# Queries', keys' and values' projections as seven products of half-size blocks instead of eight

**Profiler page.** How to read it: one execution, slowest core, us unless ns; L and a number is a source line. 1 busy time by engine, 2 the same in 40 slices (tenths; PEclk the granted TensorE clock), 3 DMA queues, 4 the chain that set the end, 5 groups by cost and what they waited for, 6 DMA issues and landing times.

```text
span 1092.8 us, 10613 instructions
## 1 busy us (share of the span) xinstructions
PE 998.8 (91%) x3533; PEld 553.8 (51%) x3533; DVE 646.3 (59%) x1497; ACT 451.3 (41%) x1165; POOL 305.5 (28%) x307
## 2 busy tenths in 40 slices
PE   8999999999999998999899797998888987877878
PEld 7887458544686475644464353555433432222324
DVE  4516265305453489787776676767557668667443
ACT  1133245211354247554644544345344354344333
POOL 3000000001000034344436354553434334443330
PEclk9999999999999999999999999999999999999999
DMA  8436433244627369999999999999999999999990
GB/s 325 148 134 231 154 113 118 77 154 173 231 87 273 132 256 423 420 422 421 421 421 420 422 421 421 420 420 422 418 421 422 421 422 420 421 420 422 413 405 27
DMA packets 46823, 347.26 MB, mean 318 GB/s; under 512 B 5072, under 2 KB 6480, under 8 KB 9264
## 3 DMA queue, kind: packets, MB, share of 16 engines
q0 software_dynamic: 37584, 269.89, 59.6%
q1 hardware_dynamic: 9184, 76.69, 18.5%
HBM read 345.25 MB, written 1.05 MB: 317 GB/s over the span
## 4 chain that ended last, share of the span: by engine, by line
PE 56%; DMA 30%; DVE 7%; ACT 5%; issue 2%; SPq 0%; POOL 0%; DVEq 0%; ACTq 0%
DMA xc_rg<-in_peer_uv,small 20%; PE pp L1138 16%; PE pp L650 8%; PE pp L686 5%; DMA spare<-in_peer_uv,small 5%; PE pp L682 4%; PE pp L668 3%; DMA tail<-in_peer_uv,small 3%; PE pp L811 3%; PE pp L789 3%; PE pp L831 3%; PE pp L1028 2%; PE pa L1093 2%; PE pp L1250 1%; DMA sm<-in_peer_uv,small 1%
## 5 line engine op out<-in xcount | busy, mean ns | idle before, releaser
L1595 ACT ACTIVATE small<-small 128x1 f32<-128x1 f32 x256 | 51.6, 202 | 321.6 <-DVE small L2308 320.6
L1609 ACT ACTIVATE diag<-ident,small 128x128 f32<-128x128 f32 x256 | 102.8, 402 | 8.4
L1138 PE MATMUL pp<-gl,diag 128*128 128x512 f32 x128 | 63.6, 620 | 20.3 <-ACT diag L1609 20.3
L1601 ACT ACTIVATE small<-small 128x1 f32<-128x1 f32 x256 | 75.4, 294 | 9.3
L1138 PE MATMUL pp<-tail,diag 128*128 128x512 f32 x128 | 63.3, 618 | 11.9 <-ACT diag L1609 11.9
L1138 PE MATMUL pp<-sm,diag 128*128 128x512 f32 x128 | 63.5, 618 | 10.9 <-ACT diag L1609 10.9
L1138 PE MATMUL pp<-ig,diag 128*128 128x512 f32 x128 | 63.3, 618 | 9.8 <-ACT diag L1609 9.7
L1138 PE MATMUL pp<-xc_rg,diag 128*128 128x512 f32 x128 | 62.9, 615 | 10.0 <-ACT diag L1609 10.0
L1138 PE MATMUL pp<-kT,diag 128*128 128x512 f32 x128 | 61.7, 604 | 9.2 <-ACT diag L1609 9.2
L1138 PE MATMUL pp<-spare,diag 128*128 128x512 f32 x128 | 61.7, 605 | 8.7 <-ACT diag L1609 8.7
L650 PE MATMUL pp<-hT,ring 128*128 128x256 f32 x320 | 69.6, 379 | 0.0
(11 more groups left out here) (493 smaller groups left out, 1894.3 us busy)
## 6 DMA issues: line engine op xcount, KB each, us to landing
ring<-in_wall SPq DMA_DIRECT2D x31, 2048.0 KB, 7.8
ring<-in_wall SPq DMA_DIRECT2D x3, 512.0 KB, 9.0
ring<-in_wall SPq DMA_DIRECT2D x1, 1280.0 KB
xs<-in_x SPq DMA_DIRECT2D x2, 512.0 KB, 3.7
post_g<-in_rows POOLq DMA_DIRECT2D x2, 512.0 KB, 7.6
tail<-in_wall SPq DMA_DIRECT2D x1, 1024.0 KB, 11.0
kT<-in_wall SPq DMA_DIRECT2D x1, 1024.0 KB, 13.0
lt<-in_sub_keys SPq DMA_DIRECT2D x1, 1024.0 KB, 7.5
```

What stands on the lines that cost most here:

```text
L1138: return nc.tensor.matmul(acc[t][:, c, :], diag[:, n * P:(n + 1) * P], rows_uv[page_of(g)][:, D + c * HALF:D + (c + 1) * HALF], start=Fals ...
L1595: nc.scalar.activation(acts[:, at:at + BATCH], dots[:, at:at + BATCH], ACT.Gelu_apprx_tanh)\
L1601: ins = nc.scalar.activation(wk[:, g % LAG:g % LAG + 1], acts[:, g % LAG:g % LAG + 1], ACT.Copy, scale=probs[:, g:g + 1])
L1609: nc.scalar.activation(diag[:, n * P:(n + 1) * P], ident[:, :], ACT.Copy, scale=wk[:, g % LAG:g % LAG + 1]).then_inc(s["diag_made"], 1)
```

**Starting point.**

| what | us |
|---|---|
| median of three executions | 1091.61 (1091.18 to 1094.55) |
| the profiled execution's own time | 1094.63 |
| span of the profiled execution | 1092.8 |
| TensorE busy in the span | 998.8 (91%) |
| VectorE busy | 646.3 (59%) |
| ScalarE busy | 451.3 (41%) |
| one ScalarE operation 128x256 out of PSUM (L1345) | 0.49 |
| one VectorE operation 128x256 (L1778) | 0.41 |

**Reference program.**

```python
SEQ, D_MODEL = 256, 1024
h = rmsnorm(x, pre_norm_g)                          # 256 x 1024
proj = jnp.einsum('bsd,de->bse', h, w_in)           # w_in: 1024 x 6144
q, k, v, g_attn, x_lru, g_lru = jnp.split(proj, SPLIT_POINTS, axis=-1)   # 1024 columns each
o = diff_attention(q, k, v, lam)                    # 8 heads, two softmaxes each
y_attn = rmsnorm(o, subln_g) * (1 - lam_init) * jax.nn.silu(g_attn)
xc = causal_depthwise_conv(x_lru, conv_w, conv_b)
y_lru = rg_lru(xc, w_r, b_r, w_i, b_i, lru_lambda) * jax.nn.silu(g_lru)
x = x + rmsnorm(concatenate([y_attn, y_lru]) @ w_out, post_norm_g)
# then the second block: two mixers, and a feed-forward over 128 gathered experts per token
```

**Change tried.** The six units q0, q1, k0, k1, v0 and v1 are each made from seven products of blocks of 512 inputs, 128 tokens and 256 outputs. VectorE makes four sums of tokens once, four sums of weights for each unit (one in place in the ring), and joins the parts at the end. ScalarE copies each of the seven parts out of PSUM in place of one copy per unit; two products are added to what a bank holds after that has been copied. The multiplication of `ig` by `lt` moves from behind the first attention scores to before them. Left out below: the list of semaphores, some of which are merged, a wait on the ones replaced by one on the identity, and three renamed waits.

```diff
@@ -424,6 +427,20 @@
         def score_sbuf(t):
             n = P * (t + 1)
             return sm[:, :].rearrange("p (c h n) -> p c h n", c=2, h=GRP)[:, :, :, 0:n]
+
+        token_sums = [a.rearrange("p (k n) -> p k n", n=P) for a in
+                      (early[:, 0:HALF], early[:, HALF:D], diag[:, :], nq[:, 2 * D:2 * D + HALF])]
+
+        def weight_sums(n):
+
+            blocks = (spare[:, 0:D], spare[:, D:2 * D], spare[:, 2 * D:3 * D]) if n % 2 == 0 \
+                else (spare[:, 3 * D:4 * D], nq[:, 0:D], nq[:, D:2 * D])
+            return [b.rearrange("p (k n) -> p k n", k=4) for b in blocks]
+
+        def parts_of(n):
+
+            home = (sm, tail)[n % 2]
+            return [home[:, i * SEQ:(i + 1) * SEQ] for i in range(7)]
 
...
@@ -617,7 +634,9 @@
 
             def begin_output():
 
-                if outs[0] >= 2:
+                if outs[0] == OUT_AT["ga0"]:
+                    pe.wait_ge(s["part_copied"], 7 * (len(SEVEN) - 1) + 5)
+                elif outs[0] >= 2:
                     pe.wait_ge(s["proj_moved"], outs[0] - 1)
                 buf = pp[:, outs[0] % 2]
                 outs[0] += 1
...
@@ -668,6 +687,53 @@
                         ins = nc.tensor.matmul(buf[:, t, 0:width], h3[:, k, t * P:(t + 1) * P], w[:, k, 0:width],
                                                start=(k == 0), stop=(k == KC - 1))
                 return ins
+
+            def seven_products(name):
+
+                n = SEVEN.index(name)
+                w, (t1, t2, t4) = take_unit(name), weight_sums(n)
+                outs[0] += 1
+                banks = pp[:, :, :, 0:SEQ].rearrange("p a b n -> p (a b) n")
+                s1, s2, s3, s4 = token_sums
+                first, second = slice(0, P), slice(P, 2 * P)
+                top, bottom, left, right = slice(0, 4), slice(4, 8), slice(0, SEQ), slice(SEQ, 2 * SEQ)
+
+                def product(bank, tokens, weights, start=False):
+
+                    out = banks[:, bank, :]
+                    for k in range(4):
+                        if name in ("v0", "v1"):
+                            ins = nc.tensor.matmul(out, tokens[:, k, :], weights[:, k, :],
+                                                   start=start and k == 0, stop=(k == 3), skip_group_check=True)
+                            continue
+                        for c in range(2):
+                            ins = nc.tensor.matmul(out[:, c * P:(c + 1) * P], weights[:, k, c * P:(c + 1) * P],
+                                                   tokens[:, k, :], start=start and (k, c) == (0, 0), stop=(k == 3),
+                                                   skip_group_check=True)
+                    return ins
+
+                if n == 0:
+                    pe.wait_ge(s["proj_moved"], OUT_AT["xl0"] + 1)
+                else:
+                    pe.wait_ge(s["part_copied"], 7 * (n - 1) + 5)
+                product(0, h3[:, top, first], w[:, top, left], True).then_inc(s["product_made"], 1)
+                product(1, h3[:, bottom, first], w[:, bottom, left], True).then_inc(s["product_made"], 1)
+                pe.wait_ge(s["tokens_summed"], 4)
+                pe.wait_ge(s["weights_summed"], 4 * n + 2)
+                if n == 0:
+                    pe.wait_ge(s["proj_moved"], OUT_AT["xl1"] + 1)
+                else:
+                    pe.wait_ge(s["part_copied"], 7 * (n - 1) + 7)
+                product(2, s3, w[:, top, right], True).then_inc(s["product_made"], 1)
+                product(3, s1, t1, True).then_inc(s["product_made"], 1)
+                pe.wait_ge(s["weights_summed"], 4 * n + 3)
+                pe.wait_ge(s["part_copied"], 7 * n + 1)
+                product(0, s2, t2).then_inc(s["product_made"], 1)
+                pe.wait_ge(s["weights_summed"], 4 * n + 4)
+                pe.wait_ge(s["part_copied"], 7 * n + 3)
+                product(2, h3[:, bottom, second], t4).then_inc(s["product_made"], 1)
+                pe.wait_ge(s["part_copied"], 7 * n + 4)
+                return product(3, s4, w[:, bottom, right])
 
             def project(name, between):
 
@@ -750,25 +816,27 @@
             turn_raw(1, 0).then_inc(s["raw_turned"], 1)
             turn_raw(0, 1).then_inc(s["turned"], 1)
             turn_raw(1, 1).then_inc(s["turned"], 1)
-            for name in ("xl0", "xl1", "q0", "q1"):
+            for name in ("xl0", "xl1"):
                 if name == "xl1":
                     pe.wait_ge(s["normed"], NT)
                 done(feature_major(name), name)
+            for name in ("q0", "q1"):
+                done(seven_products(name), name)
 
             w = take_unit("lru").rearrange("p k n -> p (k n)")
             pe.wait_ge(s["conv_done"], 1)
             for n in range(KC):
                 ins = nc.tensor.matmul(pa8[:, n, :], w[:, n * P:(n + 1) * P], xc3[:, n, :], start=True, stop=True)
             ins.then_inc(s["rgate_full"], 1)
-            done(feature_major("k0"), "k0")
+            done(seven_products("k0"), "k0")
             pe.wait_ge(s["rgate_moved"], 1)
             for n in range(KC):
                 ins = nc.tensor.matmul(pa8[:, n, :], w[:, D + n * P:D + (n + 1) * P], xc3[:, n, :],
                                        start=True, stop=True)
             ins.then_inc(s["unit_used"], 1)
-            done(feature_major("k1"), "k1")
+            done(seven_products("k1"), "k1")
             for name in ("v0", "v1"):
-                done(token_major(name), name)
+                done(seven_products(name), name)
             project("ga0", {0: lambda: scores(0), 5: lambda: turn_weights(0), 6: lambda: values(0)})
             project("ga1", {0: lambda: scores(1)})
...
@@ -1338,26 +1404,46 @@
 
             nc.scalar.activation(small[:, 2:4], small[:, 0:2], ACT.Exp)
             nc.scalar.activation(small[:, 16:24], small[:, 8:16], ACT.Exp, scale=-1.0).then_inc(s["lambda_exps"], 1)
-            for c in range(2):
-                move(f"q{c}", qT[:, c * D:(c + 1) * D].rearrange("p (a n) -> p a n", a=2))
+            def part(name, i):
+
+                n = SEVEN.index(name)
+                if i == 0 and n >= 2:
+                    act.wait_ge(s["proj_moved"], OUT_AT[SEVEN[n - 2]] + 1)
+                if i < 6:
+                    act.wait_ge(s["product_made"], 6 * n + i + 1)
+                else:
+                    act.wait_ge(s["unit_used"], UNIT_AT[name] + 1)
+                bank = pp[:, :, :, 0:SEQ].rearrange("p a b n -> p (a b) n")[:, (0, 1, 2, 3, 0, 2, 3)[i], :]
+                nc.scalar.activation(parts_of(n)[i], bank, ACT.Copy).then_inc(s["part_copied"], 1)
+
+            for name in ("q0", "q1"):
+                for i in range(7):
+                    part(name, i)
             act.wait_ge(s["rgate_full"], 1)
             for n in range(KC):
                 ins = nc.scalar.activation(rg3[:, n, :], pa8[:, n, :], ACT.Sigmoid, bias=col("b_r", n))
             ins.then_inc(s["rgate_moved"], 1)
 
+            for i in range(3):
+                part("k0", i)
             act.wait_ge(s["decay_log"], 1)
             nc.scalar.activation(lt[:, :], rg[:, :], ACT.Tanh).then_inc(s["tanh_made"], 1)
+            part("k0", 3)
+            part("k0", 4)
             step(nc.scalar.activation(xl[:, 0:KC * SEQ], rg[:, :], ACT.Exp, scale=-1.0))
-            move("k0", kT[:, 0:D].rearrange("p (a n) -> p a n", a=2))
+            for i in range(5, 7):
+                part("k0", i)
             act.wait_ge(s["unit_used"], UNIT_AT["lru"] + 1)
             for n in range(KC):
                 ins = nc.scalar.activation(ig3[:, n, :], pa8[:, n, :], ACT.Sigmoid, bias=col("b_i", n))
             ins.then_inc(s["igate_moved"], 1)
-            move("k1", kT[:, D:2 * D].rearrange("p (a n) -> p a n", a=2))
+            for i in range(7):
+                part("k1", i)
             act.wait_ge(s["mult_sq"], 1)
             nc.scalar.activation(lt[:, :], lt[:, :], ACT.Sqrt, scale=2.0).then_inc(s["mult_made"], 1)
-            for c in range(2):
-                move(f"v{c}", v3[:, :, c * HALF:(c + 1) * HALF])
+            for name in ("v0", "v1"):
+                for i in range(7):
+                    part(name, i)
 
             def exps(a):
...
@@ -1750,6 +1836,64 @@
             V.tensor_tensor(h3, raw3, factors.unsqueeze(1).broadcast_to([P, KC, SEQ]), ALU.mult).then_inc(s["normed"], NT)
             counts["normed"] = NT
             dve.wait_ge(s["normed"], NT)
+            s1, s2, s3, s4 = token_sums
+            step(V.tensor_tensor(s1, h3[:, 0:4, P:2 * P], h3[:, 4:8, P:2 * P], ALU.add), "tokens_summed")
+            V.tensor_tensor(s3, h3[:, 0:4, 0:P], h3[:, 0:4, P:2 * P], ALU.subtract).then_inc(s["tokens_summed"], 1)
+            counts["tokens_summed"] += 1
+            step(V.tensor_tensor(s2, s1, h3[:, 0:4, 0:P], ALU.subtract), "tokens_summed")
+            V.tensor_tensor(s4, h3[:, 4:8, 0:P], s2, ALU.subtract).then_inc(s["tokens_summed"], 1)
+
+            def sum_weights(name):
+
+
+                n = SEVEN.index(name)
```

(86 more changed lines are left out.)

**Effect.** Change in run time: -0.48%.

The changed kernel took 1087.27 us (median; 1087.10 to 1087.62), the kernel before 1092.93 us in the same comparison (1091.18 to 1095.15). The ratio is 0.9952 with an interval of 0.9942 to 0.9962: 5.2 us less, 4.2 to 6.3 us. (The two medians lie 5.7 us apart, within the interval.)

What follows compares the result with a forecast made beforehand. The prediction took TensorE to bound the first block's projections: about 9.5 us won, less a 3.4 us wait and 1 us of small waits, gives about 5 us less, so 1086.6 us, range 1083.0 to 1091.5.

Steps and rivals of the forecast that it cites:

- TensorE alone sets the pace of the stretch: In the first block's projections, TensorE is busy 15.00 of every 15 us, so only matmul time counts.
- 8.7 to 10.2 us are won, 9.5 in the middle: Matmul time saved in the projections: 5.4 to 6.9 us from four queries' and keys' units, 3.3 us from two values' units.
- The values' 3.3 us: Time that the two values' units, v0 and v1, were to give back together: 3.3 us.
- The sums fit for q0 to k1 and not for v0: VectorE's sums and ScalarE's copies are ready ahead of use for q0 to k1; at v0 TensorE waits about 3.4 us.
- That wait costs only its own length: At v0, the wait enters the forecast as about 3.4 us, with no further loss counted behind it.
- 1 us of small waits at 42 product boundaries: Across the projections' product boundaries, small waits may cost another 1 us in all.
- The sum of about 5 us: Net gain in the first block's projections: about 9.5 - 3.4 - 1 = 5 us.
- The won time carries to the end: Behind the projections TensorE stays on the chain, so the gain of about 5 us reaches the kernel's end.
- The strongest way to the other side: Bank handshakes through ScalarE and VectorE cost 3.4 us in four units: 13.6 against 9.5, about 1095.5 us; slower given 0.07.

**Why the prediction came out right, and which of its steps did not.**

The main cause of the measured 5.2 us: each of the six projection units has one eighth less to multiply on TensorE, which had no idle time there, and a wait in the first values' unit gives more than half of that back. With the queries' and keys' units alone made of seven products the stretch from the first matmul on normed tokens to the first attention scores was 5.24 us shorter; with the values' units alone, 3.30 us; with both, only 3.71 us, against 8.53 us once ScalarE copied that unit's first products ahead of its square root. The rest of the 5.2 us lies in the gathering stage at the end, and its cause was not isolated.

- **TensorE alone sets the pace of the stretch, so matmul time counts one to one.** Right. The stretch took 103.54 us before and 99.83 us after, and the next, up to the first gather, 264.04 and 264.06 us. What was won was carried over that stage whole.
- **8.7 to 10.2 us are won, 9.5 in the middle.** Too high by 1.0 us: 5.24 + 3.30 = 8.54 us. A unit of queries or keys takes 12.50 us in place of 13.81, because a record of 128 columns takes 0.1116 us, more than half of the 0.2158 us of one of 256. The prediction had that in a row (16 such records in 1.78 us, 12.5 us for a unit) and still averaged it with the rate of the wide records. The lower end was nearly the measured one. The values' 3.3 us was right, though its working took the queries' rate; an eighth of the values' own 27.47 us is 3.4.
- **The sums fit for q0 to k1 and not for v0, where ScalarE's square root stands ahead of the first copy; a wait of about 3.4 us.** Right in place, cause and nearly in size: 3.09 us. Both ends came earlier than forecast, the copy at 102.0 us in place of 104.5 and TensorE's demand at 99.5 in place of 101. With ScalarE's first four copies of that unit put ahead of the square root the wait was gone, and the kernel took 1082.69 us.
- **That wait costs only its own length.** Wrong; this is the term that was left out. After 3.09 us of idle time TensorE's granted clock was 0.50 to 0.52, 1.2 GHz, and the next product took 3.45 us in place of 1.73; in a second profile of the changed kernel the loss was 1.76 us. With the wait gone the clock stayed at 1.00 at the same place and 4.82 us came back, not 3.09. The Trainium skill says, in TensorE: Matmul & The Clock Gate, section "What's actually happening", that a monitor sets the array's clock by how busy it has been recently; the two kernels agree with that.
- **1 us of small waits at 42 product boundaries.** Wrong: none was there. The units whose operands and banks were ready ran at 12.50 us for 112 records, back to back.
- **The sum of about 5 us.** In the projections it is 8.54 - 3.09 - 1.72 = 3.73 us, and 3.71 were measured. The whole time still fell by 5.2 us (4.2 to 6.3), because the gathering stage at the end was shorter as well: 699.7 and 699.5 us in two profiles of the changed kernel, 700.6 to 701.4 in the two of the kernel before and one with only the merged waits. That is 0.9 to 1.9 us that the prediction had not foreseen, so 5 us against the measured 5.2 is close in part by luck: 1.0 us too much gain and a small-waits term of 1 us that wasn't there, the half clock left out, and this stage offset each other. The forecast of 1086.6 us also started from a kernel before of 1091.61 us, which measured 1092.93 in the comparison.
- **The won time carries to the end.** It did, but the gathering stage's 0.9 to 1.9 us came on top, and their cause stays open. It is not the merged waits: with them alone the ratio was 1.0002 and the stage 701.0 us. TensorE's clock over the stage doesn't account for it: with a mean of 0.98 and 614 us of busy time in both, the stage took 699.7 us in the changed kernel and 700.6 in the second profile of the kernel before. Whether the shorter projections bring it is not settled. The kernel without the wait had 700.9 us in its profile, but that was the slowest of its four executions by 0.9 us, and the kernels with only some of the units changed had 700.5 and 700.8 us. Where it arises can be read: the 50th of the 258 gathers starts 124.5 to 124.9 us after the first in all five of these profiles, the 86th at 214.2 and 214.5 us in the changed kernel and at 215.1 to 216.1 in the other three.
- **The strongest way to the other side, such a wait in four units.** It didn't come: only the first values' unit waited. (Its 13.6 us against 9.5 would have given 1095.7 us, not 1095.5.)

**What to carry to other kernels.**

When matmuls are made fewer on a TensorE without idle time, cost the narrower ones by rows of their own shape, and then follow each bank's handover through the fixed order of the engine that empties it. A long operation that waits for a third engine, set ahead of a short copy that TensorE waits for, can cost more than its delay, as the clock can be down when TensorE starts again: here 4.8 us for a wait of 3.09. Moving four copies ahead of one square root was worth 4.8 us, more than the seven products of the two units it stood in. A gain of one or two microseconds in a run of 1090 is read from marks inside the trace and not from whole times. The stretch of the projections repeated here to 0.03 us, while the gathering stage of one and the same kernel took 700.6 and 701.4 us.

**What the runs showed of the hardware that was not expected.**

An idle time of TensorE of 3.09 us, in the midst of work at full clock, was followed by 3.45 us at a granted clock of 0.50 to 0.52. In a second execution of the same kernel, with an idle time of 3.08 us, TensorE came back at full clock (1.00 over the first 0.31 us), and only then fell to 0.50, for at least the 3.30 us from 103.70 to 107.00. The time lost to the half clock was the same, 1.72 and 1.76 us. With the idle time taken out the clock stayed at 1.00.

A float32 record with 128 columns took 0.1116 us from start to start over 224 in a row, with a weight load before each, one with 256 columns 0.2158 us and one with 512 columns 0.431 us, so the same work in records of 128 columns took 3.4% longer.
